# A two-layer decoder trunk: query and key roots one projection step earlier, scores of three attention jobs inside the last projection step, sums of squares by half rows between the layers

## The chip, the cores and the metric

The kernel runs on one core of one Trainium2 chip. The metric is the time of one execution on the device in microseconds (us), as the median of the runs. One further execution was profiled; all times of instructions come from it. The engines are named as in the profile: PE is TensorE, DVE is VectorE, ACT is ScalarE, POOL is GpSimd, SP is SyncE, which here issues all transfers (DMA).

## The reference

256 tokens of 1024 features pass through two layers. Each layer adds a mixer and then a mixture of experts to the tokens, both behind an RMS norm.

```python
for layer in range(2):
    h = rms_norm(x, norm_mix_g[layer])
    x = x + (even_mixer(h, ...) if layer == 0 else odd_mixer(h, ...))
    h = rms_norm(x, norm_ffn_g[layer])
    x = x + hier_moe(h, ...)        # top group, then top 2 of its 4 experts; 16 experts, SwiGLU
```

The even mixer projects `h` to 3072 columns. Heads of kind A (4, differential attention) have queries and keys with an RMS norm of their own over 64 features, two softmax maps each and `p1 - lam * p2`; heads of kind B (8, stick-breaking) have no such norm. The odd mixer has 16 heads with normed queries and keys and a bias from a cumulated forget gate, `log_sigmoid(h @ w_f + b_f)`. Both end in an output projection of 1024 x 1024. All is in float32.

## The kernel before

The whole program is one function, `trunk`, with one instruction stream for each engine, in an order written out by hand; semaphores join the streams. What an engine does later in its stream waits for all that stands before it.

**Mixer norm.** `mix_norm` (DVE) turns sums of squares (ACT, `sum_squares`, line 609, one instruction for each 128 tokens of 1024 features) into reciprocal roots and writes the scaled tokens to `hn`. PE transposes them in four groups (`tokens_across`, line 1222), each of 128 tokens by half of the features, in the order first tokens, both halves, then second tokens. DVE takes each group out of its bank times the gain (`leave_transposed`, line 812) into `hT`.

**Projection.** 12 steps (`STEPS`), two to each unit of 512 weight columns. `PLAN` gives the kind of each unit: "norm" columns are queries and keys that need a root, "v" values. Layer 0 has 4 steps of kind norm, layer 1 has 8 (`norm_steps`). Except for the first unit of layer 0, which goes in plain float32, weights and tokens are split in a high and a low part and a step is three products (lines 1400 and 1405): high weights by high tokens, low by high, high by low. ACT makes the high parts (`weights_high`, line 619), DVE the low ones (`weights_low`, line 952, and `tokens_low`, line 944). DVE copies each step's result out of bank 0 or 1 (line 1129), and PE may not start step j before the copy of step j - 2 is out. In layer 1 PE also computes the forget gate ahead of step 0 (line 1344).

**Roots of queries and keys.** After a norm step ACT squares its columns, and PE sums them (line 1415) after the step that follows. When step `norm_steps` is copied, DVE and ACT turn the sums into roots (lines 791 to 799, with `root_guess` on ACT) and DVE splits these in three bfloat16 parts (`root_parts`, lines 1140 to 1148). PE spreads them over the partitions, one group of 128 by 512 after another (`spread_roots`, line 1357), at the start of the steps that `spread_by` names: one group in each of steps 7 to 10 of layer 0, four in step 10 and four in step 11 of layer 1. DVE applies them (line 1115).

**Attention jobs.** 8 jobs (`JOBS`) of two maps each. `scores` puts a job's scores in two banks; `first` (DVE) takes maxima, `exponentials` (ACT) the exponentials, `second` (DVE) divides by the sums, `across` (PE, line 1287) transposes the table of weights, `second` (ACT, line 681) and `third` (DVE, line 938, layer 1 only) copy it out, `weighted_values` (PE, line 1311) multiplies it by the values and `output` (ACT) copies the result. Scores of jobs 0 and 1 stand inside projection step 11 (`EARLY_AT`: before its first product in layer 0, before its third in layer 1); all else comes behind the last copy of values, job i + 1's scores ahead of job i's table.

**Experts.** After the output projection (line 1439), norm and router, a loop over quads of experts takes 96 weight blocks of 2 MB through 12 slots. SP loads a block when PE has used the slot before (`unit_used`). At the end the tokens stand in four banks (`ACC`), which `scatter` fills (line 1514). DVE copies them to `x_sb` (line 1203), one quarter after another (`moe_out`); the next layer squares from there, or SP stores them (line 526).

## Time and profile before

| | us |
|---|---|
| median of 3 runs | 1194.28 (1194.21 to 1194.29) |
| the profiled execution | 1193.95 |
| its span | 1191.0 |
| PE busy | 1134.2 (95%) |
| DVE busy | 431.7 (36%) |
| ACT busy | 173.0 (15%) |
| start to first projection product of layer 0 | 0 to 14.24 |
| projection of layer 0 | 14.24 to 92.99 |
| attention jobs of layer 0 | 92.99 to 127.75 |
| output projection to end of experts, layer 0 | 127.75 to 598.37 |
| to first projection product of layer 1 | 598.37 to 611.05 |
| projection of layer 1 | 611.05 to 692.32 |
| attention jobs of layer 1 | 692.32 to 717.41 |
| output projection to end of experts, layer 1 | 717.41 to about 1187 |

Times are counted from the start of the span. A matmul of float32 data shows as two records; matmuls overlap, and the ends of their records are modelled, so starts are the firmer numbers. "Idle before" names the wait that ended last.

### The profile page before, as it was taken

The numbers are of one execution on the slowest core, as the hardware profiler recorded it, in microseconds if no ns is written. First come the engines' busy times: TensorE is split into PE (matmuls) and PEld (weight loads), VectorE is DVE, ScalarE is ACT, GpSimd is POOL, SyncE is SP. The second block draws the span as 40 slices with busy tenths as digits, with TensorE's granted clock in tenths as the row PEclk, the third lists the DMA queues.
The fourth block names the chain that finished last, engine by engine and source line by source line (L and its number), as shares of the span: only waits on it lengthen the run. The fifth ranks groups of instructions, "written<-read, shape, count | busy, mean of one in ns | idle before, by whom it ended". The sixth has DMA issues, their size and how long they took to land.

```text
span 1191.0 us, 13835 instructions
## 1 busy us (share of the span) xinstructions
PE 1134.2 (95%) x5646; PEld 523.5 (44%) x5646; DVE 431.7 (36%) x768; ACT 173.0 (15%) x338; POOL 8.1 (1%) x36
## 2 busy tenths in 40 slices
PE   6997999999999999999979999999999999999997
PEld 5985443333333333333369864433333333333332
DVE  4655143232222232232265571532222323322223
ACT  3426101000000000000044161100000100000000
POOL 2000000000000000000000000000000000000000
PEclk9999999999999999999999999999999999999999
DMA  9678259999999999999995473899999999999996
GB/s 355 171 304 339 85 225 429 428 429 426 429 430 427 429 430 427 429 430 428 417 354 189 155 291 133 327 430 427 426 429 429 428 429 429 428 429 429 429 429 270
DMA packets 53903, 439.28 MB, mean 369 GB/s; under 512 B 14192, under 2 KB 14192, under 8 KB 29296
## 3 DMA queue, kind: packets, MB, share of 16 engines
q1 hardware_dynamic: 53872, 438.85, 88.9%
q8 instruction: 21, 0.34, 0.1%
q14 instruction: 10, 0.08, 0.0%
HBM read 437.79 MB, written 1.05 MB: 368 GB/s over the span
## 4 chain that ended last, share of the span: by engine, by line
PE 84%; DMA 9%; DVE 3%; ACT 2%; issue 1%; SPq 1%; another core or an unknown queue 0%; DVEq 0%; ACTq 0%
PE bank L1502 49%; PE bank L1405 8%; PE bank L1439 5%; PE bank L1481 4%; PE bank L1514 4%; DMA ring<-in_moe_w_gate 4%; DMA ring<-in_moe_w_up 4%; PE bank L1400 3%; PE bank L1546 1%; PE bank L1490 1%; PE bank L1311 1%; PE bank L1222 1%; PE bank L1539 1%; PE bank L1415 1%; PE bank L1262 1%
## 5 line engine op out<-in xcount | busy, mean ns | idle before, releaser
L1502 PE MATMUL bank<-ring,work 128*64 128x512 f32 x2304 | 510.6, 594 | 10.9 <-DVE work L1194 6.3
L1502 PEld LDWEIGHTS bank<-ring,work 128*64 128x64 f32 x2304 | 161.7, 137 | 342.8 <-issue 327.3
L1184 DVE TENSOR_SCALAR work<-work 128x512 f32<-128x512 f32 x32 | 13.7, 427 | 456.0 <-ACT work L770 456.0
L1186 DVE RECIPROCAL work<-work 128x512 f32<-128x512 f32 x32 | 107.3, 3353 | 1.1
L773 ACT ACTIVATE attention<-bank 128x512 f32<-128x512 f32 x32 | 19.1, 597 | 531.0 <-PE bank L1502 531.0
L1481 PE MATMUL bank<-x_sb,root_y 128*64 128x512 f32 x272 | 65.6, 604 | 2.1 <-DVE root_y L1076 2.1
L1191 DVE TENSOR_TENSOR work<-bank,work 128x512 f32<-128x512 f32 x32 | 22.1, 692 | 112.8 <-PE bank L1502 112.8
L1502 PE MATMUL bank<-ring_over_qk,work 128*64 128x512 f32 x256 | 57.7, 593 | 2.5 <-DMA ring_over_qk<-in_moe_w_gate 2.5
L1502 PE MATMUL bank<-ring_over_v,work 128*64 128x512 f32 x256 | 57.7, 592 | 0.0
L1502 PE MATMUL bank<-ring_spare,work 128*64 128x512 f32 x256 | 57.6, 592 | 0.0
L1439 PE MATMUL bank<-ring,hn 128*128 128x512 f32 x128 | 55.7, 593 | 1.2 <-ACT hn L686 0.7
L952 DVE TENSOR_TENSOR w_low<-ring,w_high 128x2048 fp32r<-128x2048 f32 x22 | 49.4, 2287 | 11.6 <-ACT w_high L619 11.6
L770 ACT ACTIVATE work<-bank 128x512 f32<-128x512 f32 x32 | 19.1, 597 | 227.8 <-PE bank L1502 227.8
L619 ACT ACTIVATE w_high<-ring 128x2048 fp32r<-128x2048 f32 x22 | 40.7, 1899 | 7.5 <-PE bank L1405 6.7
L1514 PE MATMUL bank<-attention,root_ln 64*128 64x512 f32 x128 | 31.8, 613 | 6.3 <-ACT attention L773 6.3
L1439 PEld LDWEIGHTS bank<-ring,hn 128*128 128x128 f32 x128 | 24.0, 190 | 30.3 <-issue 29.4
L1481 PEld LDWEIGHTS bank<-x_sb,root_y 128*64 128x64 f32 x272 | 19.6, 138 | 40.4 <-issue 38.1
L1502 PEld LDWEIGHTS bank<-ring_over_qk,work 128*64 128x64 f32 x256 | 18.2, 137 | 39.7 <-issue 35.4
L1502 PEld LDWEIGHTS bank<-ring_over_v,work 128*64 128x64 f32 x256 | 18.4, 137 | 36.6 <-issue 35.8
L1502 PEld LDWEIGHTS bank<-ring_spare,work 128*64 128x64 f32 x256 | 18.4, 137 | 36.6 <-issue 36.6
L1514 PE MATMUL bank<-attention,root_x 64*128 64x512 f32 x128 | 31.8, 615 | 0.0
L1405 PE MATMUL bank<-h_high,w_high 128*128 128x256 f32 x224 | 31.0, 291 | 0.0
(218 smaller groups left out, 935.7 us busy)
## 6 DMA issues: line engine op xcount, KB each, us to landing
ring<-in_moe_w_gate SPq DMA_DIRECT2D x48, 2048.0 KB, 26.8
ring<-in_moe_w_up SPq DMA_DIRECT2D x48, 2048.0 KB, 28.9
ring<-in_moe_w_down SPq DMA_DIRECT2D x48, 2048.0 KB, 27.4
ring_over_qk<-in_moe_w_gate SPq DMA_DIRECT2D x16, 2048.0 KB, 30.1
ring_over_v<-in_moe_w_up SPq DMA_DIRECT2D x16, 2048.0 KB, 29.9
ring_spare<-in_moe_w_down SPq DMA_DIRECT2D x16, 2048.0 KB, 30.6
ring<-in_ab_w_in SPq DMA_DIRECT2D x12, 1024.0 KB, 14.2
ring<-in_c_w_in SPq DMA_DIRECT2D x12, 1024.0 KB, 14.5
```

What stands on the lines that cost most here:

```text
L619: act.activation(w_high[u % 2][:, part, :], win_view(u)[:, part, :], ACT.Copy).then_inc(s.w_high, 1)
L770: act.activation(sig, GATE[:, :], ACT.Exp, scale=-1.0).then_inc(s.gate_exp, 1)
L773: act.activation(y, Y[:, :], ACT.Copy).then_inc(s.y_out, 1)
L952: tt(w_low[u][:, part, :], win_view(u)[:, part, :], w_high[u % 2][:, part, :].bitcast(F32), ALU.subtract).then_inc(s.w_low, 1)
L1186: nc.vector.reciprocal(sig, sig).then_inc(s.gate_step, 1)
L1191: tt(hid, UP[:, :], sig, ALU.mult).then_inc(s.hid_ready, 1)
L1400: last = mm(bank[j % 2][:, :], x_part[:, c, P * t:P * (t + 1)], w[:, c, :], start=(n == 0 and c == 0), stop=(final and c == NC - 1))
L1405: last = mm(bank[j % 2][:, T * half:T * (half + 1)], w[:, c, col:col + P], x_part[:, c, :], start=(n == 0 and half == 0 and c == 0), stop= ...
L1439: last = mm(bank[2 + q][:, :], oT[:, c, P * t:P * (t + 1)], wout_view(c // SUB)[:, c % SUB, HALF * h:HALF * (h + 1)], start=(c == 0), stop ...
L1481: last = mm(MISC[SLOTS * h:SLOTS * (h + 1), :], take[:, t, :], x_sb[:, t, HALF * h:HALF * (h + 1)], start=(t == 0), stop=(t == NT - 1))
L1502: last = mm(b[SLOTS * half:SLOTS * (half + 1), :], left(h, k), expert_rhs(slot, k, half), start=(h == 0 and k == 0), stop=(h == 1 and k == ...
L1514: mm(ACC[2 * t + half][:, :], giveT[k % 2][r, P * t:P * (t + 1)], y[r, :], start=False, stop=False, skip_group_check=True).then_inc(s.scat ...
```

## The change

Six edits, of which the first three touch the projection and the jobs:

- The last sums of squares move from behind step `norm_steps` to between its first and second product. ACT makes the first guess of the root ahead of that step's high parts, and DVE makes the roots ahead of the step's copy; the step's low parts (`weights_low`) now come behind the roots and that copy.
- The spreads of layer 1 move from steps 10 and 11 to 9 and 10, ahead of the third product; those of layer 0 keep their steps.
- Scores of jobs 0 and 1 stand ahead of the first product of step 11 in both layers. Scores of job 2 stand ahead of its third product, and in layer 0 the table of job 0 too. DVE's parts of this move with them.
- At the end of layer 0, ACT squares the tokens in four parts of 512 columns: quarters 2 and 3 straight from their banks, then 0 and 1 from `x_sb`. DVE copies quarters 2 and 3 behind the squares of the same bank. The root adds two half sums.
- The scaled tokens go to a place of their own (`rooted`), and are transposed by halves of the features (`BY_HALF`). The forget gate, ACT's high parts of the tokens and the first product of layer 0 start on the first half.
- At the end of layer 1, ACT copies quarters 2 and 3 and DVE 0 and 1.

```diff
+BY_HALF = (0, 2, 1, 3)
-SPREAD_FROM = (7, 10)
-EARLY_AT = ((STEPS - 1, 0), (STEPS - 1, 2))
+SPREAD_FROM, SPREAD_TO, SPREAD_AT = (7, 9), (11, 11), (0, 2)
+SCORED, ACROSS = 3, (1, 0)
...
+        rooted = qk_flat[:, NT * D:].rearrange("p (t d) -> p t d", t=NT)
...
# ACT
-                    else:
-                        act.wait_ge(layers[layer - 1].moe_out, 2 * (t + 1))
-                    sum_squares(s, t)
+                        sum_squares(s, t)
-                act.wait_ge(s.ht_psum, 8 * layer + 4)
-                act.wait_ge(s.ht_ready, 8 * layer + 4)
                 for h in range(2):
+                    act.wait_ge(s.ht_ready, 8 * layer + 2 * (h + 1))
...
+                    if j == norm_steps[layer]:
+                        root_guess(s, roots_before(layer, "qk"), 96, 0, T)
                     if j % 2 == 0 and j // 2 + 1 < UNITS:
                         weights_high(layer, j // 2 + 1)
...
+                for q in (2, 3):
+                    act.wait_ge(s.scattered, scattered_all(last_quad, q))
+                    if layer + 1 == LAYERS:
+                        act.activation(x_sb[:, 1, HALF * (q - 2):HALF * (q - 1)], ACC[q][:, :],
+                                       ACT.Copy).then_inc(rest_out, 1)
+                        continue
+                    act.activation(qk_flat[:, HALF * q:HALF * (q + 1)], ACC[q][:, :], ACT.Square,
+                                   accum_out=ssq[:, q:q + 1]).then_inc(squares_summed, 1)
+                for q in range(2 if layer + 1 < LAYERS else 0):
+                    act.wait_ge(s.moe_out, q + 1)
+                    act.activation(qk_flat[:, HALF * q:HALF * (q + 1)],
+                                   x_sb[:, 0, HALF * q:HALF * (q + 1)], ACT.Square,
+                                   accum_out=ssq[:, q:q + 1]).then_inc(squares_summed, 1)
# DVE
-                    if to_split and j > 0:
+                    if j == norm_steps[layer]:
+                        dve.wait_ge(s.sumsq_psum, norm_steps[layer])
+                        own(root(s, roots_before(layer, "qk"), SUM_BANK[0:96, 0:T], 96, 0, T, HD))
...
+                    elif to_split and j > 0:
                         weights_low(layer, to_split)
...
                         first(layer, 1)
+                        second(layer, 0)
+                        first(layer, 2)
...
                     if j == norm_steps[layer]:
-                        dve.wait_ge(s.sumsq_psum, norm_steps[layer])
...
+                        weights_low(layer, to_split)
                         if layer == 0:
                             make_tables()
...
+                for q in range(4 if layer + 1 < LAYERS else 2):
+                    dve.wait_ge(s.scattered, scattered_all(last_quad, q))
+                    if q >= 2:
+                        dve.wait_ge(squares_summed, squares_by(layer, "ffn1") + q - 1)
# PE
-                tokens_across(layer, 0, range(4), 2)
+                tokens_across(layer, 0, BY_HALF, 2)
-                pe.wait_ge(s.ht_ready, 8 * layer + 4)
                 if layer == 1:
                     for c in range(NC):
+                        if c % SUB == 0:
+                            pe.wait_ge(s.ht_ready, 8 * layer + 2 * (c // SUB + 1))
...
+                        if j == normed and n == 1:
+                            sums(j)
+                        if n == SPREAD_AT[layer]:
+                            if spread_by(layer, j):
+                                pe.wait_ge(s.root_done, 1)
+                            spread_roots(spread_by(layer, j - 1), spread_by(layer, j))
-                        if (j, n) == EARLY_AT[layer]:
+                        if (j, n) == (STEPS - 1, 0):
                             first_scores()
+                        if (j, n) == (STEPS - 1, 2):
+                            scores(layer, 2)
+                            if ACROSS[layer]:
+                                pe.wait_ge(s.proj_out, STEPS * layer + STEPS - 1)
+                                across(layer, 0)
...
+                                if whole(layer, u) and c == SUB and half == 0 and j == 0:
+                                    pe.wait_ge(s.ht_ready, 8 * layer + 4)
```

## Rows read from the trace of the kernel before

**Rows 1.** Windows by stage: length, busy us (instructions) by engine, granted clock, DMA share, GB/s.

```profile
92.99:127.75 34.76, 25.84 (x169) 17.29 (x169) 20.05 (x55) 23.18 (x58) 0.00 (x0) 1.00 0.76 302
...
598.37:611.05 12.68, 6.98 (x33) 5.84 (x33) 9.86 (x15) 9.61 (x11) 0.00 (x0) 0.87 1.05 387
611.05:663.08 52.03, 52.03 (x414) 50.74 (x413) 30.78 (x34) 18.40 (x17) 0.00 (x0) 1.00 0.56 203
```

**Rows 2.** Windows of 4 us around the first experts of layer 0.

```profile
172.00:176.00 4.00, 4.00 (x20) 1.48 (x22) 2.71 (x16) 0.00 (x0) 0.00 (x0) 1.00 0.21 88
```

**Rows 3.** Timeline, start of layer 0: start, length, engine, line, operation [idle before].

```profile
10.00 3.33 PE L1222 MATMUL bank<-ident,hn 128*128 128x128 f32 x16 [10.00 <-DVE hn L822]
...
12.85 1.29 DVE L812 TENSOR_TENSOR hT<-bank,gain_mix 128x512 f32<-128x512 f32 x2 [0.16 <-PE bank L1222]
...
14.24 6.07 PE L1405 MATMUL bank<-hT,ring 128*128 128x256 f32 x27 [0.91 <-issue]
```

**Rows 4.** Timeline, layer 0, projection steps 4 to 6.

```profile
44.07 1.99 PE L1400 MATMUL bank<-w_low,h_high 128*128 128x512 f32 x8
...
44.74 4.49 DVE L952 TENSOR_TENSOR w_low<-ring,w_high 128x2048 fp32r<-128x2048 f32 x2 [2.50 <-ACT w_high L619]
...
49.76 0.41 DVE L791 TENSOR_SCALAR root_x<-bank 96x256 f32<-96x256 f32 x1
...
54.31 0.28 DVE L1148 CAST attention<-root_ln 32x256 bf16<-32x256 f32 x1
...
55.97 2.08 PE L1405 MATMUL bank<-h_high,w_low 128*128 128x256 f32 x16
```

**Rows 5.** Timeline, layer 0, step 11 and the first jobs.

```profile
85.97 0.50 PE L1251 MATMUL bank<-bias_a,ident_bf 128*128 128x384 bf16 x2
...
87.25 2.11 PE L1400 MATMUL bank<-w_high,h_high 128*128 128x512 f32 x8
...
93.02 0.69 DVE L1129 COPY v_sb<-bank 128x512 f32<-128x512 f32 x1 [4.52 <-PE bank L1400]
...
96.41 0.17 DVE L911 RECIPROCAL rinv<-rsum 128x4 f32<-128x4 f32 x1
...
97.14 0.92 PE L1311 MATMUL bank<-attention,v_sb 128*128 128x256 f32 x4
...
98.27 0.55 PE L1287 MATMUL bank<-ident,attention 128*128 128x128 f32 x3 [0.20 <-DVE attention L920]
```

**Rows 6.** Timeline, end of layer 0 and start of layer 1.

```profile
600.03 1.06 ACT L609 ACTIVATE qkT<-x_sb 128x1024 f32<-128x1024 f32 x1
...
603.28 3.64 PE L1222 MATMUL bank<-ident,hn 128*128 128x128 f32 x16 [4.91 <-DVE hn L822]
...
607.70 3.69 PE L1344 MATMUL bank<-hT,wf 128*96 128x256 f32 x16 [0.78 <-DVE hT L812]
...
611.97 2.35 DVE L944 TENSOR_TENSOR h_low<-hT,h_high 128x1024 fp32r<-128x1024 f32 x2
...
615.07 2.08 PE L1405 MATMUL bank<-h_low,w_high 128*128 128x256 f32 x16
```

**Rows 7.** Line 746, ScalarE's square of half a row: ns min/median/max.

```profile
L746 ACT ACTIVATE work<-x_sb x6: 629/629/630, 135.7 to 739.0; 128x512 f32<-128x512 f32 x6
```

**Rows 8.** Timeline, layer 1, projection steps 9 to 11.

```profile
673.27 1.98 PE L1400 MATMUL bank<-w_high,h_low 128*128 128x512 f32 x8
...
675.72 1.06 PE L1357 MATMUL bank<-attention,sel_head 96*64 96x256 bf16 x16 [0.47 <-DVE attention L1148]
...
683.10 2.71 DVE L1115 SCALAR_TENSOR_TENSOR qkT<-qkT,g_qk,bank 128x512 f32<-128x512 f32 x4
```

**Rows 9.** Waits of PE from 683 to 722 us: total, times, longest.

```profile
PE bank L1311 <- DVE attention L938: 2.1, 3, 0.7
PE bank L1255 <- DVE v_sb L1129: 0.8, 1, 0.8
```

**Rows 10.** Timeline of SyncE's queue at the end of the kernel.

```profile
1188.36 0.33 SPq L526 DMA_DIRECT2D out<-x_sb  x1
```

More of the change, by code:

```diff
@@ L377, in roots_before, with squares_by, scattered_all @@
             return names.index(which) + 1 + ROOTS_EVEN * layer
+        def squares_by(layer, which):
+            counts = (("mix", NT if layer == 0 else 2 * NT), ("ffn0", 2), ("ffn1", 2))
+            n = 3 * NT * layer
+            for name, count in counts:
+                n += count
+                if name == which:
+                    return n
+        def scattered_all(quad, q):
+            return quad * (4 * QUAD) + (4 * (QUAD - 1) + q + 1)
         def place(k, u):
@@ L395, in spread_by @@
             groups, first = norm_steps[layer], SPREAD_FROM[layer]
-            return min(groups, max(0, -(-groups * (j - first + 1) // (STEPS - first))))
+            return min(groups, max(0, -(-groups * (j - first + 1) // (SPREAD_TO[layer] - first))))
         def spread(column, shape):
@@ L810, in leave_transposed @@
                     t, h = g // 2, g % 2
-                    dve.wait_ge(s.ht_psum, 8 * layer + 4 * n + g + 1)
+                    place_of_g = g if n else BY_HALF.index(g)
+                    dve.wait_ge(s.ht_psum, 8 * layer + 4 * n + place_of_g + 1)
                     tt(hT[:, SUB * h:SUB * (h + 1), P * t:P * (t + 1)],
@@ L826, in mix_norm @@
                     dve.wait_ge(gains_loaded, GAINS)
-                leave_transposed(layer, 0, gain_mix, range(4), 2)
+                leave_transposed(layer, 0, gain_mix, BY_HALF, 2)
             def mixed_and_normed(layer):
@@ L1360, in spread_roots, with sums @@
                         last.then_inc(s.root_spread, 1)
+                def sums(j):
+                    pe.wait_ge(s.squared, norm_steps[0] * layer + j)
+                    for half in range(2):
+                        c = 2 * (j - 1) + half
+                        last = mm(SUM_BANK[0:96, 0:T], slide[:, 30 - 2 * c:126 - 2 * c],
+                                  squares[(j - 1) % 2][:, T * half:T * (half + 1)],
+                                  start=(c == 0), stop=(c == 2 * normed - 1))
+                    last.then_inc(s.sumsq_psum, 1)
                 def first_scores():
@@ L1384, in _ @@
                         products = [(win_view(u), hT)]
+                        pe.wait_ge(s.ht_ready, 8 * layer + 2)
                     else:
@@ L1409, in _ @@
                     last.then_inc(s.proj_psum, 1)
-                    if 1 <= j <= normed:
-                        pe.wait_ge(s.squared, j)
-                        for half in range(2):
-                            c = 2 * (j - 1) + half
-                            last = mm(SUM_BANK[0:96, 0:T], slide[:, 30 - 2 * c:126 - 2 * c],
-                                      squares[(j - 1) % 2][:, T * half:T * (half + 1)],
-                                      start=(c == 0), stop=(c == 2 * normed - 1))
-                        last.then_inc(s.sumsq_psum, 1)
+                    if 1 <= j < normed:
+                        sums(j)
                 pe.wait_ge(s.proj_out, STEPS * layer + STEPS)
                 for i in range(JOBS + 2):
-                    if 1 <= i < JOBS - 1:
+                    if SCORED <= i + 1 < JOBS:
                         scores(layer, i + 1)
@@ L1426, in _ @@
                         sub_sums(s)
[L1427 removed]
+                    if 1 + ACROSS[layer] <= i < JOBS + 1:
                         across(layer, i - 1)
```

71 lines of the change are left out of this document (38 added, 33 removed).

## The prediction

> **What bounds the kernel now.** I read the profile in this order: busy time by stage, then the waits of TensorE (PE), then the timeline of each stretch that the diff touches, then the transfers. The sum by stage [rows 1] shows two kinds of stretch. In a projection, PE is busy for all of its time (52.03 of 52.03 us between 611.05 and 663.08): only fewer PE instructions, or a wait removed, can help there. In the attention jobs of layer 0, PE is busy for 25.84 of 34.76 us, and from the end of layer 0 to the first projection product of layer 1 for 6.98 of 12.68 us. These two stretches hold most of what could be won in the stages that the diff edits. The expert stages, some 840 us of the 1191, are not edited.
>
> What is won before an expert stage passes through it only if the weight stream moves too, since DMA is then at its limit. The slice from 172 to 176 us shows the engines of DMA nearly idle (share 0.21) [rows 2]: all that was asked for has been moved, and SyncE's next load waits for the first slot that PE frees. So PE starts the stream, and an earlier PE shifts stream and experts alike. I price the edits as plain shifts.
>
> **Layer 0, start.** The four groups of transposes end at 13.33 and the four evictions at 12.85 + 1.29 = 14.14; PE's first product starts at 14.24 [rows 3]. After the change the two groups of the first half go first, and the product needs only the first two evictions, which are out when the third begins, by 12.85. PE then starts when its transposes end, at about 13.35. Its fifth chunk needs the other two evictions (14.14) and comes some 1.7 us later, so that wait costs nothing. Gain **0.88 us**. Its cover: the first weight unit must be there by 13.35; if it is not, the gain is 0. All later steps of this projection are full of PE work, so the shift stays.
>
> **Layer 0, roots a step ahead.** The last sums of squares move between the first and second product of step 4 (the second starts at 44.07) [rows 4]. Their number and place between products cost PE the same as before. VectorE then starts the root chain near 45.2, not at 49.76. The chain lasts 54.31 + 0.28 - 49.76 = 4.83, so it ends near 50.0; the copy of step 4 (0.7) follows, then the low parts of unit 3, which were made at 44.74 and now wait behind the root: 50.7 + 4.49 = 55.2. PE reads them at 55.97. The margin is 0.8 us, so this part costs **nothing**. ScalarE's high parts of unit 3 wait behind its two root activations too; these stand near the front of the chain, and VectorE, kept by it until 50.0, asks for the high parts only then. The spreads of layer 0 keep their steps. So the roots give nothing by themselves in layer 0.
>
> **Layer 0, three jobs' scores and the first table in step 11.** Scores of one job take 87.25 - 85.97 = 1.28 us of PE, and the first table's transposes 0.55 as modelled, some 0.45 until PE can go on [rows 5]. Added before the last product, with one more change from products to other work (I take 0.15), they put off the last copy of values, now at 93.02 to 93.71, by 1.28 + 0.45 + 0.15 = 1.88. What do they save behind it? The second table's transposes now come at 98.27, 4.56 after that copy. After the change only scores of job 3 (1.28) and the weighted values of job 0 (0.92 modelled, about 0.8) stand ahead of them: 2.1. VectorE's work for job 1 takes 98.27 - 96.41 = 1.86 from the copy on, so it is just in time. The saving is 4.56 - 2.1 = 2.46, less 1.88: gain **0.6 us**. Bounds: 0 if ScalarE, whose exponentials of job 3 release the next scores, is not ahead too, and 0.9 if the change of work costs nothing and the transposes 0.3.
>
> **End of layer 0 to layer 1.** Before, ScalarE's second square of 1024 columns starts at 600.03, when VectorE's fourth copy is out, and lasts 1.06 [rows 6]. Now it squares four halves: two straight from the accumulators, two from the copied rows. A half took 0.629 [rows 7], so four take 2.5, hardly less than 2 x 1.06 = 2.12 plus the wait. They can start only when the last pair of scatters is out, about 598.4, and end near 601.0 and not 601.2: gain 0.2, between -0.1 and 0.4. VectorE's copies of the last two quarters wait for the squares of the same banks and end near 600.3; the root starts at 601.0, so the wait is covered.
>
> Then the forget-gate products start at 607.70, behind the fourth eviction, though PE's transposes ended at 603.28 + 3.64 = 606.92 [rows 6]. With halves first they follow at once: 0.75 more. What is late next is the low part of the tokens on VectorE: 611.97 + 2.35 = 614.3, less the 0.2; PE took it up at 615.07 and would ask 0.95 sooner, at 614.1 [rows 6]. So it is just in time, and I count 0.05 of loss. Sum here **0.9 us** (0.6 to 1.2).
>
> Two notes on rules. The granted clock was 1.2 GHz in most of the transposes behind the idle 5 us, and 2.4 GHz again before the forget-gate products: its mean over this stretch is 0.87 of full [rows 1]. The Trainium skill ("TensorE: Matmul & The Clock Gate", Part 1) has the array at half rate after idleness until it has been busy for a while; the trace agrees. By that rule products that come 0.95 sooner could begin at half rate: this is a rival below.
>
> VectorE's late copies are ordered behind ScalarE's squares. The Trainium skill ("PSUM — Partial Sum Buffer", PSUM bank collisions raise a hardware error) forbids two engines to read one bank at once; without that order the copies would end at 600.0 as now, and the sum would be the same, as both lie before the root.
>
> **Layer 1, roots a step ahead.** PE now idles 0.47 before the first spreads at 675.72, waiting for the root's last part [rows 8]; that goes, with some 0.1 of drain around it: -0.55. In exchange the scores of jobs 0 and 1 move from the third to the first product of step 11 and need all eight roots applied. The second four spreads stand before the last product of step 10, so PE has 1.06 + 1.98 (the product that starts at 673.27) = 3.04 of work until it wants the scores. VectorE begins to apply them 0.3 to 0.7 after the first spread and needs 2.71 for four [rows 8], 3.0 to 3.4 in all, and 0.1 to be seen: a new stall of 0.05 to 0.5, I take 0.3. The third job's scores add another change of work, 0.15. Net **0.1 gain**, between a gain of 0.5 and a loss of 0.5.
>
> **Layer 1, jobs.** From 683 to 722 PE waited 0.8 for the copy of values, which stays, and three times 0.7 at the drain of the last jobs, which stay [rows 9]; otherwise it was full. Moving 1.5 us of scores ahead of the copy moves work, and removes no idle time: **0**.
>
> **End.** ScalarE copies the last two quarters beside VectorE. The fourth copy would be out 0.4 sooner than now, when its transfer is issued at 1188.36 [rows 10]. But four transfers of 256 KB already follow at 0.6, about the pace at which the transfers themselves go (an estimate: 0.6 each, at the some 430 GB/s of the expert stages). I take 0.1, between 0 and 0.4.
>
> Sum: 0.88 + 0.6 + 0.9 + 0.1 + 0 + 0.1 = **2.6 us**. The profiled execution took 1193.95 (span 1191.0 and 2.95 around it); 1193.95 - 2.6 = 1191.35. The median of the runs is 0.33 above, 1194.28, so I forecast **1191.7**. About 0.2%, 2.4 us, is what a measurement of this kernel can tell from no change: the line is at 1191.9, so the forecast stands just on its faster side.
>
> **Rivals.** (A) The forecast: the terms hold each within its bounds, 1190.7 to 1192.6. Chance 0.62; a little over half of it lies under 1191.9.
> (B) The roots come late in layer 1's step 11, or the added work in step 11 of layer 0 delays ScalarE's chain as much as it saves. Then 0.6 and 0.1 turn to 0 and -0.5: 1191.7 + 1.2 = 1192.9. For it speaks that PE holds no slack there and VectorE's four roots take 2.71; against it that VectorE has nothing else in its queue then. Chance 0.15; same.
> (C) More is won: the first-product gain, both bounds of the jobs and of the transition, 0.5 in layer 1, 0.4 at the end: 1190.3. Chance 0.09; faster.
> (D) The expert stages keep their stream where it was and swallow what layer 0 won (0.88 + 0.6): 1193.2; the slice of DMA at 172 us [rows 2] speaks against it. Chance 0.04; same.
> (E) The forget-gate products begin at half rate. They took 3.69 at full clock [rows 6]; the low stretch would have to last up to 0.3 longer on earlier work, or, at worst, throughout, and cost 3.35: 1192.0 to 1195.0. Chance 0.04; same in the main.
> (F) Slower: the low parts of unit 3 in layer 0 are late for step 6. They decide once VectorE's root chain starts more than 0.8 later than I have it, that is after 46.0. If ScalarE's square or its root activations held it until the end of step 4, as now (49.76), unit 3 would be late by 4.56 - 0.8 = 3.8 us and the time 1195.5. Against it: PE, ScalarE and VectorE all have the inputs of the sums by 44.07. Chance 0.06.
>
> **How the numbers follow.** Faster: 0.09 and 0.44 of A's 0.62, 0.53. Slower: F, and a bit of E, 0.06. Same: the rest, 0.41. The range 1190.2 to 1193.2 holds A, B, C and D.
>
> **What would show it.** First projection product near 13.4. Low parts of unit 3 made after the root and no PE idle at step 6 of layer 0. The last copy of values in layer 0 one microsecond later than now, and the out projection 1.5 earlier. Squares ending 0.2 sooner against the last scatter, forget-gate products right behind the transposes. No idle before the spreads of layer 1, but some 0.3 before the first scores of step 11. Both expert stages of the same length as now. The prediction fails first if the new wait in step 11 of layer 1 is a microsecond, or if unit 3 is late in either layer.

## The result and the profile after

The changed kernel took 1190.01 us (median of 8 executions, 1189.23 to 1192.69) against 1194.32 (8 executions, 1193.82 to 1198.02) beside it: a ratio of 0.9953 [0.9942, 0.9965], 4.3 us less. The forecast was 1191.7, 2.6 us less; 1190.01 lies 0.2 us below its range. The profiled execution took 1189.95, with a span of 1188.2 against 1191.0. A product of float32 data leaves two records; counts of products below are counts of records.

The stages first, against [rows 1]; the columns are length, busy us (instructions) by engine, granted clock, DMA share, GB/s.

```profile
93.00:127.57 34.57, 27.13 (x162) 18.14 (x161) 17.82 (x47) 23.02 (x58) 0.00 (x0) 0.95 0.75 304
596.58:608.34 11.76, 7.19 (x32) 6.21 (x33) 9.31 (x15) 10.28 (x15) 0.00 (x0) 0.71 1.05 387
608.34:660.40 52.06, 52.06 (x415) 50.77 (x413) 31.41 (x34) 18.02 (x17) 0.00 (x0) 1.00 0.57 210
```

Layer 1's projection up to step 9 is as before, 52.06 us and full. The way from the last scatters of layer 0 to it is 0.91 shorter (611.05 - 596.38 = 14.67 before, 608.34 - 594.58 = 13.76 now). But in both stretches that the diff shortens the granted clock is lower than it was: 0.95 where it was 1.00, and 0.71 where it was 0.87.

The start of layer 0, in the timeline of the kernel after, answers to [rows 3].

```profile
10.00 3.66 PE L1266 MATMUL bank<-ident,qkT 128*128 128x128 f32 x16 [10.00 <-DVE qkT L861]
...
12.84 0.69 DVE L841 TENSOR_TENSOR hT<-bank,gain_mix 128x512 f32<-128x512 f32 x1 [0.16 <-PE bank L1266]
...
13.45 3.75 PE L1471 MATMUL bank<-hT,ring 128*128 128x256 f32 x13
```

The first product starts at 13.45 (forecast 13.35). The kernel before starts at 14.24 and has begun as many products by 17 us: 13 in 3.04, for 3.75 here. The unit's 64 products end at 28.21 against 28.29. The first of them, up to 15 us, show why; first the kernel before, then the kernel after, with min/median/max in ns behind the count:

```profile
L1405 PE MATMUL bank<-hT,ring x4: 379/379/454, 14.2 to 15.0; 128*128 128x256 f32 x4
L1471 PE MATMUL bank<-hT,ring x4: 524/634/635, 13.5 to 14.7; 128*128 128x256 f32 x4
```

Up to about 15.0 each takes 634 ns for 379, and they start 0.43 us apart for 0.22. What was won was lost again while TensorE (PE) ran slowly.

Steps 4 to 6 of layer 0's projection, in the same columns, answer to [rows 4].

```profile
45.04 0.42 DVE L819 TENSOR_SCALAR root_x<-bank 96x256 f32<-96x256 f32 x1 [2.89 <-PE bank L1412]
...
49.61 0.28 DVE L1160 CAST attention<-root_ln 32x256 bf16<-32x256 f32 x1
...
50.64 4.49 DVE L991 TENSOR_TENSOR w_low<-ring,w_high 128x2048 fp32r<-128x2048 f32 x2
...
55.85 1.36 PE L1471 MATMUL bank<-h_high,w_low 128*128 128x256 f32 x10
```

The root runs from 45.04 to 49.89 (forecast 45.2 to 50.0), the low parts of unit 3 end at 55.13 (55.2), and PE takes them at 55.85 without idling: the margin is 0.7, and 0.8 was forecast.

Step 11 of layer 0 and the first jobs, against [rows 5]:

```profile
94.61 0.69 DVE L1184 COPY v_sb<-bank 128x512 f32<-128x512 f32 x1 [1.17 <-PE bank L1464]
...
96.64 0.92 PE L1355 MATMUL bank<-attention,v_sb 128*128 128x256 f32 x4
...
97.40 0.49 PE L1331 MATMUL bank<-ident,attention 128*128 128x128 f32 x3
```

The last copy of values comes 1.59 later, the second table 0.87 earlier, the scores behind it 0.93 (100.80 for 101.73). At the scores that start at 111.65 the lead is 0.18 (before: 111.83), and the output projection starts at 127.57 for 127.75. Windows of the same kernel between show why:

```profile
104.00:107.00 3.00, 1.34 (x10) 1.15 (x11) 1.67 (x4) 2.27 (x5) 0.00 (x0) 1.00 1.02 418
107.00:110.00 3.00, 3.00 (x10) 2.00 (x10) 0.21 (x1) 2.35 (x4) 0.00 (x0) 0.53 1.02 407
110.00:112.00 2.00, 1.42 (x9) 0.81 (x9) 1.69 (x4) 1.45 (x5) 0.00 (x0) 0.85 1.13 451
```

PE was busy for 1.34 of 3 us, and then the next 3 us, full of work, were granted 0.53: mostly the lower level, 1.2 GHz. The kernel before, busy for 4.01 of the 8 us from 104 on, has 1.00 there.

Then the lead appears that no edit explains. These are the rows of PE at the head of layer 0's expert stage, first of the kernel before, then of the kernel after.

```profile
166.02 3.34 PE L1481 MATMUL bank<-x_sb,root_y 128*64 128x512 f32 x8 [1.08 <-DVE root_y L1076]
...
172.00 0.65 PE L1502 MATMUL bank<-ring,work 128*64 128x512 f32 x2 [0.87 <-DVE work L1091]
```

```profile
165.84 1.94 PE L1540 MATMUL bank<-x_sb,root_y 128*64 128x512 f32 x8 [1.08 <-DVE root_y L1115]
...
170.17 2.37 PE L1561 MATMUL bank<-ring,work 128*64 128x512 f32 x10 [0.87 <-DVE work L1130]
```

The same eight gathering products take 3.34 and 1.94; the granted clock was 0.57 from 166 to 170 in the kernel before, and 1.00 in this one. The experts start 1.83 sooner. At the head of layer 1's expert stage six products of 512 columns take 4.14 before (at 750.84) and 2.82 now (at 747.72).

The transition, against [rows 6, 7]:

```profile
597.16 0.59 ACT L796 ACTIVATE qkT<-bank 128x512 f32<-128x512 f32 x1
...
599.09 0.16 DVE L854 SCALAR_TENSOR_TENSOR root_x<-ssq 128x2 f32<-128x2 f32 x1 [0.44 <-ACT qkT L800]
...
601.15 3.69 PE L1266 MATMUL bank<-ident,qkT 128*128 128x128 f32 x16 [4.58 <-DVE qkT L861]
...
604.63 4.06 PE L1389 MATMUL bank<-hT,wf 128*96 128x256 f32 x16
...
608.34 2.25 PE L1471 MATMUL bank<-h_high,w_high 128*128 128x256 f32 x16
```

From the last scatters the transposes come 0.33 sooner (forecast 0.2), the forget gate follows them 0.94 sooner (0.75), and its products take 4.06 for 3.69, as their first part is at the lower level (0.62 granted from 604 to 606).

Layer 1, steps 10 and 11, against [rows 8, 9], the last two rows being waits of PE from 680 to 720 us:

```profile
670.68 1.06 PE L1402 MATMUL bank<-attention,sel_head 96*64 96x256 bf16 x16
...
677.81 2.72 DVE L1168 SCALAR_TENSOR_TENSOR qkT<-qkT,g_qk,bank 128x512 f32<-128x512 f32 x4 [0.97 <-PE bank L1402]
...
680.68 0.32 PE L1299 MATMUL bank<-cum_neg,sel_head 96*128 96x384 bf16 x1 [0.21 <-DVE qkT L1168]
...
PE bank L1355 <- DVE attention L977: 2.1, 3, 0.7
PE bank L1331 <- DVE v_sb L1184: 0.8, 1, 0.8
```

No idle before the spreads, a new wait of 0.21 (forecast 0.3), and the waits of the jobs as they were. The end, against [rows 10]: SyncE issues the four stores from 1183.70 on, in 1.93, and the span ends 6.3 us after the last scatters begin, as before.

### The profile page after: what moved, and what is told of

It reads as the page before. It is cut to its first block, busy times and chain, and to the rows that moved or that the text cites. A ratio compares the mean times of both kernels' runs of the same rounds, so it can differ in the third digit from the quotient of the medians.

```text
span 1188.2 us, 13852 instructions
## 1 busy us (share of the span) xinstructions
PE 1133.9 (95%) x5646; PEld 524.0 (44%) x5646; DVE 431.2 (36%) x766; ACT 174.7 (15%) x344; POOL 8.1 (1%) x36
## 4 chain that ended last, share of the span: by engine, by line
PE 85%; DMA 9%; DVE 3%; ACT 2%; issue 1%; SPq 1%; another core or an unknown queue 0%; ACTq 0%; DVEq 0%
PE bank L1561 49%; PE bank L1471 8%; PE bank L1498 5%; PE bank L1573 5%; PE bank L1540 4%; DMA ring<-in_moe_w_gate 4%; DMA ring<-in_moe_w_up 4%; PE bank L1464 4%; PE bank L1605 1%; PE bank L1549 1%; PE bank L1355 1%; PE bank L1266 1%; PE bank L1412 1%; PE bank L1598 1%; PE bank L1306 1%
```

## The experiments

Theory W: the change is worth its waits, about 2.6 us; the rest of the gain is the clock, since stretches at the lower level fall elsewhere and there are fewer. Rival M: the parts themselves win more than the prediction gave them. All times below are medians; "beside" is the kernel before on the same chip; the clock is the mean over the executions.

| kernel | us (executions) | beside | ratio [95%] | clock |
|---|---|---|---|---|
| before_again | 1195.68 (12) | 1195.89 | 1.0003 [0.9993, 1.0014] | 0.9934 |
| after_again | 1190.87 (5) | 1195.89 | 0.9966 [0.9953, 0.9979] | 0.9940 |
| after_third | 1191.36 (8) | 1195.08 | 0.9965 [0.9952, 0.9978] | 0.9946 |
| old_end | 1189.67 (5) | 1195.89 | 0.9959 [0.9946, 0.9971] | 0.9950 |
| warm_start | 1191.14 (5) | 1195.89 | 0.9967 [0.9955, 0.9980] | 0.9924 |
| no_scores | 1192.60 (12) | 1194.88 | 0.9981 [0.9971, 0.9991] | 0.9934 |
| old_mid | 1192.95 (12) | 1194.88 | 0.9980 [0.9968, 0.9991] | 0.9931 |
| roots_late | 1192.93 (12) | 1195.58 | 0.9976 [0.9965, 0.9988] | 0.9930 |
| start_whole | 1193.75 (12) | 1195.58 | 0.9978 [0.9967, 0.9988] | 0.9940 |
| start_only | 1195.62 (12) | 1195.58 | 0.9993 [0.9984, 1.0003] | 0.9915 |
| busy_after | 1189.83 (6) | 1194.88 | 0.9948 [0.9929, 0.9967] | 0.9965 |
| busy_before | 1190.89 (12) | 1194.88 | 0.9971 [0.9956, 0.9985] | 0.9975 |
| busy2_after | 1189.99 (6) | 1195.08 | 0.9946 [0.9929, 0.9962] | 0.9975 |
| busy2_before | 1193.25 (12) | 1195.58 | 0.9980 [0.9963, 0.9997] | 0.9965 |
| busy2_no_scores | 1190.45 (6) | 1195.08 | 0.9957 [0.9940, 0.9974] | 0.9973 |
| busy2_old_mid | 1188.42 (6) | 1195.08 | 0.9940 [0.9926, 0.9955] | 0.9990 |
| filled_old_mid | 1188.00 (6) | 1195.86 | 0.9938 [0.9923, 0.9953] | 0.9985 |
| filled_after | 1190.41 (6) | 1195.86 | 0.9942 [0.9923, 0.9960] | 0.9970 |

**Both kernels again.** No edit.

> The kernel before, unchanged, measured as a candidate. The change moved the median by 4.3 us, but the span of its profiled execution only by 2.8 (1191.0 to 1188.2); the time around the span was 2.95 before and 1.75 in every execution after. Theory 'outside': the kernel before has 2.9 us around each of its spans, and the change took 1.2 of them. Theory 'scatter': the kernel before has 1.75 around most spans too, the profiled execution was odd, and the other 1.2 to 1.5 us lie in the spans themselves, because the stretches in which TensorE ran at 1.2 GHz fall differently from one execution to the next; then its spans go from 1191 to about 1194 and their granted clock varies with them. Ratio to itself 1.000 within 0.001.

> The changed kernel, unchanged, as a second measurement. Both theories: ratio 0.996 to 0.998, spans 1187.5 to 1191, 1.7 around them. If the ratio comes out near 0.9978 (2.6 us), the first measurement was off and not my sum.

> The changed kernel unchanged, beside kernels with parts undone. Theory 'waits and clock': 3.5 to 4.8 us faster than the kernel before, its executions spread over 3 us, and the slower ones the ones with the lower mean clock: spans of about 1188 us at 0.995 to 0.997 and 1189 to 1191 us at 0.993. Rival 'more won': spans that do not order by clock.

The kernel before came out level with itself, but on a wider spread than the three times shown ahead of the prediction: its spans run from 1191.7 to 1196.8 in 117 executions, all above the 1191.0 of the profiled one. Around the span lie 1.96 us on the mean, and over 2.05 in only 29 of them; the profiled execution had 2.95. So the base of the forecast was an execution short in its span and long around it, and the two nearly cancelled. The spans of after_third order roughly by clock: 1187.5 and 1188.0 at 0.997 and 0.996, 1188.2 to 1190.7 at 0.994. In the kernel before the order is loose: 56 executions at 0.993 have spans from 1191.7 to 1196.3. The clock is on record to 0.001, which is 1.2 us, and the slow products of the first microseconds do not show in it, so it can't explain single executions of the unfilled kernels. Windows of PE at four places, of before_again and then of after_third, show the sort of difference; after the length stand busy us, granted clock, DMA share and GB/s.

```profile
104.00:112.00 8.00, 4.01 (x26) 1.00 1.04 423
158.00:170.00 12.00, 10.93 (x46) 0.72 0.95 404
598.00:610.00 12.00, 6.30 (x29) 0.86 1.05 387
742.00:760.00 18.00, 16.93 (x71) 0.81 0.69 275
```

```profile
104.00:112.00 8.00, 5.72 (x24) 0.79 1.05 422
158.00:170.00 12.00, 9.25 (x49) 1.00 0.97 411
598.00:610.00 12.00, 8.60 (x44) 0.86 1.05 387
742.00:760.00 18.00, 15.07 (x83) 1.00 0.87 348
```

Both heads of the expert stages are slowed in this execution of the kernel before, more than in the first; in after_third, after_again and the first profile of the changed kernel neither is, and the stretch at 104 to 112 is. Over all executions of the unedited kernels the mean granted clock is 0.9933 before (117) and 0.9947 after (21): (1 - clock) x mean span is 8.0 and 6.3 us, so on the mean the change saves about 1.6 us of clock.

**The end as before, and work ahead of the start.** old_end has all four last copies on VectorE. warm_start puts 14 identity products that nobody reads ahead of the first transposes:

```
+            def keep_busy(bank_of, n, cols=P):
+                for _ in range(n):
+                    mm(bank_of[:, 0:cols], ident[:, :], ident[:, 0:cols], start=True, stop=True,
+                       skip_group_check=True)
...
+                if layer == 0:
+                    keep_busy(bank[7], 14)
                 tokens_across(layer, 0, BY_HALF, 2)
```

> The changed kernel with the end of the last layer as before: VectorE copies all four quarters and SyncE waits for it alone. My sum: 0.1 us slower than the changed kernel, at most 0.4. Theory 'outside': 1.2 to 1.5 us slower, with 2.9 around the span, if the end of the kernel is what holds it.

> The changed kernel with 14 products of the identity with itself, 128 columns each, that nobody reads, ahead of the first transposes, while TensorE has nothing to do. In the trace after, the first 64 products took 14.76 us where they took 14.05 before, so of the 0.8 us that the earlier start won only 0.1 were left. Theory 'clock': the array still ran at 1.2 GHz in the first products, as it had been idle until 10.0 and now starts earlier; kept busy, transposes take less than 3.3 us, the 64 products 14.0, and the kernel is 0.7 to 1.0 us faster. Theory 'weights': the first products wait for the transfer of the weights; then the 64 products take 14.8 as before and nothing is won.

old_end is not slower by anything that can be told, and its span ends 6.3 after the last scatters: the end is worth nothing. warm_start ends its first unit at 27.37, 0.84 sooner than the changed kernel. That alone does not show that the unread products did it: the transposes still take 3.65, with 0.50 granted from 10 to 13 us, and roots_late below ends its first unit at 27.31 without any. What speaks for the clock and against waiting for weights is the products' own length, 634 ns in the kernel after and 379 in warm_start. The whole was no faster (0.7 to 1.0 us was expected), and its mean clock was the lower, 0.9924: its trace has stretches at the lower level at 105, 160, 600 and 747 us. A gain at one place was given back at others.

**One part undone at a time.** no_scores: SCORED = 2 and no table in step 11. old_mid: squares of whole rows after the copies, forget gate after all four evictions. start_whole: layer 0's tokens in the old order, with the old waits. roots_late: sums and root chain after step `norm_steps`, spreads up to step 11. start_only: all of these undone but the start, with the end by two engines.

```
-SCORED, ACROSS = 3, (1, 0)
+SCORED, ACROSS = 2, (0, 0)
...
-                            pe.wait_ge(s.ht_ready, 8 * layer + 2 * (c // SUB + 1))
+                            pe.wait_ge(s.ht_ready, 8 * layer + 4)
...
-SPREAD_FROM, SPREAD_TO, SPREAD_AT = (7, 9), (11, 11), (0, 2)
+SPREAD_FROM, SPREAD_TO, SPREAD_AT = (7, 10), (STEPS, STEPS), (0, 0)
```

> The changed kernel with one part undone: the third job's scores and the first table go back from the last projection step to the job loop. Theory 'waits' (the part is worth what its waits show, 0.6 us, and the half-rate stretch of TensorE at 107 to 111 us is not its doing): the first table starts 0.9 us later and the end of layer 0's jobs 0.6 later if the clock behaves alike, the whole 0.3 to 1.0 us slower than the changed kernel. Rival 'clock' (the earlier table only made room for a half-rate stretch at 107 to 111 us, which before had not): the granted clock between 90 and 120 us is back at 1.00, the output projection is at 127.5 to 127.8 us, and the whole is within 0.3 us of the changed kernel.

> The changed kernel with the transition from layer 0 to layer 1 as before: squares of whole rows after the copies, and the forget gate's products after all four transposed parts. Theory 'waits': from the last scatter of layer 0 (596.4 before, 594.6 after) to the first product of layer 1 takes 14.67 us again instead of 13.76, 0.9 slower. Rival 'shifted clock': the stretch at half rate moves with the gap, so the same distance is 13.9 to 14.3 us and the whole less than 0.5 slower.

> The changed kernel with layer 0's tokens whole again (order and waits of before). Theory 'waits are worth nothing here' (the first products run at half rate until about 17 us whenever they start): unit 0 ends at 28.2 to 28.3 us as in both kernels and the total is within 0.3 us of the changed kernel. Forecast as on record: 0.88 slower. If the stretch at 107 to 111 us is gone with it, the start edit had placed it.

> The changed kernel with the roots of queries and keys where they were before (after their projection step, spread to the last step). Forecast by waits: layer 0 the same, layer 1 about 0.1 us slower, total within 0.3 of the changed kernel. Rival 'one drop fewer comes only with all parts': mean clock 0.993 to 0.994 and 1 to 2 us slower than the changed kernel, as for the other two parts undone.

> The changed kernel with all parts undone but layer 0's tokens by halves and the output by two engines: the kernel before with the first product 0.8 us earlier. Forecast by waits: 0.9 us faster than before. Theory 'start moves the drop': the stretch at half rate at 107 to 111 us, which every kernel with this edit shows and the kernel before does not, is there, and the total is 0 to 1.5 us faster than before. Rival 'each drop is independent': no drop at 107 to 111.

In these totals every part looks worth some 2 us: where the changed kernel had 0.9953 to 0.9966, each of the four has 0.9976 to 0.9981. By mean spans the four lose 2.0, 2.3, 2.4 and 2.4, together 9.1, and the whole change is worth 4.85: they do not add up. The runs show two reasons.

One is the clock. For no_scores, old_mid and roots_late it is back at 0.993, that of the kernel before, which is 1.5 to 2.0 us by (1 - clock) x span. For start_whole it is 0.9940, 0.8 us; the rest of its 2.4 is not explained, and 0.88 or at most 0.3 was expected.

The other is that the parts lean on one another. roots_late was to cost 0.1. At a granted clock of 1.00 its trace has 107.84 us from layer 1's first product to the output projection, where the changed kernel has 106.30 and the kernel before 106.36. Of PE's waits from 607 to 716 us two are longer than in the changed kernel: 0.5 for the root's last part, as in the kernel before, and this new one:

```profile
PE bank L1297 <- ACT attention L681: 0.9, 1, 0.9
```

With late roots the scores of jobs 0 and 1 stand right ahead of those of job 2, and PE waits for ScalarE's exponentials in between. So the early roots are worth 1.5 where the third job's scores stand in step 11, and next to nothing without them; the forecast's 0.1 holds for both edits together (106.35 in start_only, below, which has neither).

In two of the other traces the parts cost what their waits said, or somewhat more. no_scores reaches the output projection 1.03 later, 0.92 of it behind the first unit (0.6 expected), and has the low stretch at 107 us too, so its rival fell. old_mid takes 14.53 from the last scatters to the first product (14.67 expected, 13.76 in the changed kernel).

start_only gains nothing in its total, with the lowest clock of all, 0.9915, though its waits were to give 0.9. Its first unit ends at 27.64, 0.65 sooner than in the kernel before; from there to the output projection it takes 100.82 for 99.46, as it has the low stretch at 106 us, which the profiled kernel before lacks. How much of the earlier start arrives differs from trace to trace: the first unit ends at 28.29, 28.47 and 28.57 in the three unfilled ones with the old order, and between 27.31 and 28.33 in the eight with the new order and no unread products.

That the start edit places the stretch at 107 to 111 us was another thought, and it fell: start_whole, without that edit, shows it too. Windows of PE in start_whole:

```profile
104.00:112.00 8.00, 5.36 (x22) 0.79 1.05 423
158.00:170.00 12.00, 10.93 (x51) 0.72 0.98 397
```

What does place it stays open; of the unfilled kernels only the kernel before lacks it.

**Idle time filled in both kernels.** The same unread products go into PE's idle stretches, at the same places in each kernel: ahead of the first transposes (20; 30 in the busy2 and filled kernels), in the job gaps of layer 0 (8; 8 and 6 in the richer fill), three times in each head of the experts' stage (4, 5, 4; 5, 5, 4), ahead of layer 1's transposes (20).

```
+                    if layer == 0 and i + 1 == A_HEADS + 2:
+                        keep_busy(bank[7], 8)
...
                 residual(2)
+                keep_busy(UP, 5)
...
                 last.then_inc(rank_psum, 1)
+                keep_busy(UP, 5)
```

> The changed kernel with unread 128x128 identity products put into TensorE's idle stretches: ahead of the first transposes (20), in the gap of layer 0's third job (8), in both heads of the experts' stage (4, 5 and 4) and ahead of layer 1's first transposes (20). Theory 'clock' (after idle time TensorE is granted half its clock for a while, and that is where executions differ): mean granted clock 0.998 or more, no stretch below 0.97 after 20 us, 1187 to 1189 us, and executions within 1 us. Rival 'drops come anyway': the mean clock stays at 0.992 to 0.996 with the stretches elsewhere, and the time is that of the changed kernel within 0.7 us.

> The kernel before with the same unread products at the same places. Theory 'waits' (the change is worth its waits, about 2.6 us of the measured 4.3, and the clock the rest): with the half-rate stretches gone from both kernels, this one is 2.0 to 3.2 us slower than busy_after. Rival 'more won' (the change's own parts win over 4 us): it is 3.7 us or more slower than busy_after at equal mean clocks.

> The changed kernel with unread identity products in its idle stretches, more than the first time: 30 ahead of the first transposes, 8 and 6 ahead of the third and fourth jobs of layer 0 that weigh by the logistic, 5, 5 and 4 in each head of the experts' stage, 20 ahead of layer 1's transposes. Theory 'clock': the executions at a mean clock of 0.998 or more have spans of 1184.5 to 1186 us, and they are more than half of all; median 1187 us. Rival: the fill only moves the drops and the median stays at 1189.5 to 1190.

> The kernel before with the richer fill of unread products. Theory 'waits': at equal mean clock (0.998 and above) 2.0 to 3.2 us slower than the filled changed kernel (1185.6 and 1185.7 there), so spans of 1187.6 to 1188.9. Rival 'more won': 3.7 us or more slower, 1189.3 and above.

The fill raises the clock, but does not hold it in every execution, and the medians forecast for both filled changed kernels were missed (1187 to 1189 and 1187; measured 1189.83 and 1189.99). That is what makes the comparison: the executions can be matched by clock. At a mean clock of 0.999 or more the filled kernel before has spans of 1187.0 to 1187.8, median 1187.5 (9 executions), and the filled changed kernel, with filled_after below, 1184.6 to 1185.7, median 1184.8 (6). The difference is 2.7 us, and the same for busy_before and busy_after, which ran beside each other (medians 1187.35 of 4 and 1184.7 of 2): W, and not M, whose bound was 3.7. The executions are few, and a step of the recorded clock is worth 1.2 us. The filled kernel before at 0.994 has 1194.2 (6 executions), 6.7 above its own 0.999; by (1 - clock) x span, 0.005 is 6.0 us. So in the filled kernels a microsecond of clock costs about one of time. It need not elsewhere: after_again and after_third lose 3.4 us of clock up to the end of PE's work where the first profile of the changed kernel loses 5.1, and their spans are only 0.7 and 0.2 shorter, as the difference lies at about 600 us, where PE idles.

These are windows of busy_before, profiled at full clock:

```profile
104.00:112.00 8.00, 5.80 (x41) 1.00 1.04 427
158.00:170.00 12.00, 11.86 (x73) 1.00 0.99 421
598.00:610.00 12.00, 10.51 (x75) 1.00 1.05 387
742.00:760.00 18.00, 17.90 (x110) 1.00 0.86 350
```

The traces at full clock also size the parts, the fill being equal:

> The same fill, with the third job's scores and the first table back in the job loop. Theory 'waits': at equal mean clock it is 0.6 us slower than the filled changed kernel (0.3 to 1.0), though without the fill this part undone cost about 2.4 us. Rival 'more won': it is 1.5 us or more slower at equal clock too.

> The same fill, with the transition from layer 0 to layer 1 as before (squares of whole rows, the forget gate's products after all four transposed parts). Theory 'waits': at equal mean clock it is 0.9 us slower than the filled changed kernel (0.6 to 1.2). Rival 'more won': 1.5 us or more.

From the end of the first unit to the first experts of layer 0 it takes 142.11 in busy2_no_scores (27.45 to 169.56) and 142.14 in busy_before, but 141.30 in busy2_after and busy2_old_mid: the scores and the table in step 11 are worth 0.8 (forecast 0.6). From the last scatters of layer 0 to layer 1's first product it takes 13.74 in busy2_old_mid, and 12.20 and 12.21 in busy2_no_scores and busy2_after, which have the new transition: 1.5 for that part, where 0.9 was forecast. Rows of the transition show how, first in busy_before, then in busy2_after:

```profile
601.16 2.19 PE L1222 MATMUL bank<-ident,hn 128*128 128x128 f32 x16 [0.26 <-DVE hn L822]
604.58 3.69 PE L1354 MATMUL bank<-hT,wf 128*96 128x256 f32 x16 [1.24 <-DVE hT L812]
607.93 2.25 PE L1415 MATMUL bank<-h_high,w_high 128*128 128x256 f32 x16
```

```profile
599.60 2.38 PE L1266 MATMUL bank<-ident,qkT 128*128 128x128 f32 x16
601.91 3.67 PE L1399 MATMUL bank<-hT,wf 128*96 128x256 f32 x16
605.23 2.25 PE L1481 MATMUL bank<-h_high,w_high 128*128 128x256 f32 x16
607.28 2.35 DVE L983 TENSOR_TENSOR h_low<-hT,h_high 128x1024 fp32r<-128x1024 f32 x2
609.69 2.18 PE L1481 MATMUL bank<-h_low,w_high 128*128 128x256 f32 x16
611.71 2.08 PE L1481 MATMUL bank<-h_high,w_high 128*128 128x256 f32 x16
```

At full clock the transposes need 2.2 and not 3.6, so VectorE's evictions are what the forget gate waits for, 1.24, and halves first take that whole wait away; at half rate it was 0.78 [rows 6]. But part of it is given back at once. VectorE's low parts of the tokens end at 607.28 + 2.35 = 609.63, and PE takes them up at 609.69; from its first product to the next step PE needs 6.48 us, where filled_old_mid, with the old transition, needs 5.93 (606.54 to 612.47); in the unfilled changed kernel, which starts later, it was 5.96. That is 0.55 for which the prediction counted 0.05, and the transition is worth 1.0 on the whole.

The executions at 0.999 and above that ran beside each other with the same fill agree: busy2_after has 1185.6 and 1185.7, busy2_no_scores 1186.2 and 1186.7, busy2_old_mid a median of 1186.65 (4). The parts cost 0.8 and 1.0 there, below the 1.5 of their rivals.

The worth of the start at full clock is not settled. With 20 unread products ahead, the first product of the changed kernel starts at 12.43 (busy_after), 0.89 sooner than the 13.32 of busy_before, but its profiled execution has 0.50 granted from 12 to 15 us. With 30, they delay the transposes themselves, from 9.9 to between 10.55 and 11.21, in four of the five traces with halves first, and in busy2_old_mid and filled_after the first product waits for its weights until 13.05 and 13.45, the case for which the prediction gave 0. So no filled trace shows the start undisturbed. The 2.7 us less the other parts leave it some 0.8, which is an estimate.

**A version that beats both.** The filled old_mid had held its clock best. It ran again beside the filled changed kernel.

> busy2_old_mid again on this chip, as the candidate that beats both kernels: 1188.4 us median there. If the held clock (0.999 mean) was no accident, the median is 1187.5 to 1189.5 us again, 6 to 7 us faster than the kernel before. If it was, it is 1189.5 to 1191 like the filled changed kernel.

> busy2_after again on the same chip. At mean clock 0.999 its spans should again be 1184.5 to 1186 us, 0.9 to 1.5 us below the filled old_mid at the same clock, and 2.0 to 3.2 below the filled kernel before (1187.5). How many of its executions hold that clock decides whether its median is below filled_old_mid's or above.

filled_old_mid: 1188.00, 0.9938 [0.9923, 0.9953] of the kernel before, in two runs of two, with 11 of 12 executions at 0.998 or more. The changed kernel had 0.9953 to 0.9966. Their intervals overlap; the mean spans of the filled one, over both of its runs, are 1186.8 against 1188.9. It is the fastest in the median, though the filled changed kernel has the fastest executions of all (1184.6), for that one holds 0.999 in only 6 of 18. The intervals of the two filled kernels overlap, so their order is not shown; that both beat the kernel before by 0.4% or more is. The profiled execution of filled_after is one of the low ones; windows of PE:

```profile
158.00:170.00 12.00, 12.00 (x51) 0.72 1.01 431
742.00:760.00 18.00, 18.00 (x101) 0.91 0.83 334
```

Whether the new transition costs the filled kernel its clock, or chance does, stays open.

## Why the prediction missed, by its steps

**The waits held, one excepted.** First product at 13.45 (13.35), no cost of the root chain in layer 0 with 0.7 of margin (0.8), the last copy 1.59 later and the table 0.87 earlier, the transition 0.91 shorter (0.9), a new wait of 0.21 in layer 1 (0.3), expert stages that pass on what comes before: 424.4 us from the first experts' product to the last scatters in both kernels for layer 0, and 424.2 and 424.6 for layer 1. Rival B's late roots, rival D's swallowed lead and rival F's late unit did not come. The exception shows at full clock alone: the low parts of the tokens, counted at 0.05, cost 0.55 there.

**The terms at full clock:** start open, at most 0.9 and some 0.8 by what the others leave (0.88), scores and table 0.8 (0.6), transition 1.5 less 0.55 (0.9), layer 1 0.1 or less (0.1; from its first product to the gathering 144.66 in busy_before and 144.59 in filled_old_mid, which has the new roots), end 0 (0.1). Without the start they add up to 1.9; the forecast was 2.6, and spans at full clock differ by 2.7.

**The step that failed** is "I price the edits as plain shifts", and with it the line that takes 2.6 from one execution's 1193.95. It holds TensorE's clock for the same in both kernels. The clock went from 0.9933 to 0.9947 on the mean, 1.6 us, and 2.7 + 1.6 = 4.3, the gain measured. That the sum comes out so exactly is partly luck, since 2.7 comes from filled kernels and 1.6 from unfilled ones. Over all unedited executions the mean spans differ by 4.85 (1193.8 and 1188.9); the remaining 0.5 is not explained, nor is why the changed kernel is granted more.

**The first term** failed in the unfilled kernels by the same cause in small: 0.1 of 0.88 in the first profile. It took the first products at their usual pace whenever they started. In the kernel after they run at about half rate until some 15 us, and the 16 transposes ahead of them take 3.66, where they take 2.20 in busy_before. The granted clock of those rows reads 1.00, so only the durations show it. In the notes on rules I had the rule of the Trainium skill ("TensorE: Matmul & The Clock Gate", Part 1), the array at half rate after idleness until it has been busy for a while; the trace agrees, and it speaks against the start term. I applied it to the forget gate alone. There rival E was right in kind: 4.06 for 3.69, 0.37, where it gave 0.3 to 3.35, and the 0.94 won by order outweighed it.

**Rival C** gave 1190.3, nearly the number, for another reason: its waits at their best bounds. The chances had no case for a clock that differs between the kernels, in either direction, though [rows 1] showed 0.87 in the transition.

**The change did two things to the clock.** In the profiled executions TensorE lost 5.1 us of clock before and 5.1 after, so the difference of those two spans, 2.8, is mostly the waits. The other saving shows only in many executions, and one profile could not have given it.

## What to carry to other kernels

Look for TensorE's granted clock in each stage of more than one execution before taking one for the base; a difference of a few tenths of a per cent can be a stretch at the lower level that is there or not. To size a part of a change of that order, match executions by mean clock, or fill the idle time in both kernels: parts undone singly cost here 2.0 to 2.4 us each where the waits in their traces gave 0.4 to 1.5. Ask also which part makes room for another: losing the early roots alone cost 1.5 us of waits, and next to nothing once the third job's scores were out of step 11 too. A fill must not delay what stands behind it, or it hides the part that is to be sized. A wait removed from in front of a slow engine is worth what that engine does with it, so weigh the rate of the work that moves forward, not only its start.

## What the runs showed of the hardware

Executions of the same kernel have stretches at 1.2 GHz at different places and in different number: the profiled ones of the kernel before lost 5.1 and 8.5 us of clock, and the filled kernels' clocks run from 0.994 to 1.000. Most stretches follow time in which PE idled or did small work, but three came with PE busy throughout: at 158 us in busy_after and filled_after, and at 744 us in busy2_after, there after the router's products of 20 columns (16 in 2.71 us).

```profile
740.00:745.00 5.00, 5.00 (x39) 4.55 (x37) 2.27 (x6) 1.13 (x4) 0.00 (x0) 0.94 0.68 220
745.00:750.00 5.00, 5.00 (x10) 2.65 (x11) 3.30 (x21) 0.21 (x1) 0.00 (x0) 0.50 1.01 433
```

Products that nobody reads raised the mean clock from between 0.993 and 0.995 to between 0.9965 and 0.999. 14 of them ahead of the start (5.74 us) delayed nothing in warm_start; 30 delayed the transposes by up to 1.3 us.
